# Reordering the first tiles and the input loads of a hybrid attention layer

**Profiler page.** One profiled execution on the slowest core, in us unless ns is written; L12 is line 12 of the kernel. 1 busy time (PEld: TensorE's weight loads), 2 busy tenths in 40 slices (PEclk: granted clock), 3 DMA queues, 4 the chain that ended last, 5 costly groups with the idle time before them and its releaser, 6 DMA issues.

```text
span 1037.3 us, 17403 instructions; the slowest of 8 cores (1028.0 to 1037.3 us)
## 1 busy us (share of the span) xinstructions
PE 964.2 (93%) x5752; PEld 480.8 (46%) x5752; DVE 435.9 (42%) x935; ACT 368.8 (36%) x697; POOL 209.6 (20%) x281
## 2 busy tenths in 40 slices
PE   2698999999887998899998999999999999999998
PEld 0354455444435785444443444444444444444443
DVE  4365566666663664555777312121331212121111
ACT  3365455555445894235675111112000211111000
POOL 1255233333332002432533120000000000010000
PEclk9899999999998999999999999999999999999999
DMA  9999323000017899600322083442288244439391
GB/s 223 242 201 176 62 35 52 11 11 12 11 39 179 184 251 266 128 1 1 53 45 42 1 137 60 68 76 41 51 140 155 51 82 81 72 61 142 71 146 59
DMA packets 66006, 96.46 MB, mean 93 GB/s; under 512 B 28160, under 2 KB 39168, under 8 KB 63744
## 3 DMA queue, kind: packets, MB, share of 16 engines
q0 software_dynamic: 28624, 50.99, 31.7%
q1 hardware_dynamic: 36864, 44.20, 14.6%
q10 hardware_dynamic: 432, 0.16, 0.1%
HBM read 133.74 MB, written 12.58 MB: 141 GB/s over the span
## 4 chain that ended last, share of the span: by engine, by line
PE 78%; DVE 6%; DMA 6%; issue 4%; ACT 4%; DVEq 0%; ACTq 0%; SPq 0%; POOLq 0%
PE psall L721 15%; PE psall L698 14%; PE psall L688 14%; PE psall L382 12%; PE psall L529 5%; DMA arena<-xt 3%; PE psall L593 2%; DVE arena L1074 2%; PE psall L540 2%; PE psall L477 2%; PE psall L495 2%; DMA v_scr<-arena 2%; PE psall L499 2%; DVE arena L1060 2%; PE psall L557 1%
## 5 line engine op out<-in xcount | busy, mean ns | idle before, releaser
L382 PE MATMUL psall<-arena 128*128 128x512 bf16 x1032 | 240.2, 383 | 16.7 <-DVE arena L1074 12.1
L698 PE MATMUL psall<-arena 128*128 128x512 bf16 x704 | 166.3, 379 | 1.9 <-DVE arena L1226 1.9
L688 PE MATMUL psall<-arena 128*128 128x512 bf16 x704 | 166.3, 379 | 0.0
L1288 DVE TENSOR_TENSOR arena<-arena,psall 128x512 bf16<-128x512 f32 x88 | 60.5, 687 | 242.8 <-PE psall L698 239.8
L382 PEld LDWEIGHTS psall<-arena 128*128 128x128 bf16 x1032 | 97.5, 98 | 128.1 <-issue 27.7
L721 PE MATMUL psall<-arena 128*128 128x512 bf16 x704 | 152.4, 379 | 3.1 <-DVE arena L1288 2.1
L983 ACT ACTIVATE arena<-psall 128x512 f32<-128x512 f32 x88 | 52.5, 597 | 254.1 <-PE psall L688 254.1
L721 PEld LDWEIGHTS psall<-arena 128*128 128x128 bf16 x704 | 68.7, 98 | 86.8 <-issue 4.5
L698 PEld LDWEIGHTS psall<-arena 128*128 128x128 bf16 x704 | 68.8, 98 | 85.2 <-issue 2.3
L688 PEld LDWEIGHTS psall<-arena 128*128 128x128 bf16 x704 | 68.9, 98 | 83.1
L1403 POOL TENSOR_TENSOR arena<-arena 128x512 bf16<-128x512 f32 (+1 forms) x72 | 72.2, 1021 | 130.4 <-PE psall L557 63.2
(11 more groups left out here) (115 smaller groups left out, 923.4 us busy)
## 6 DMA issues: line engine op xcount, KB each, us to landing
arena<-w_gu_t POOLq DMA_DIRECT2D x22, 1024.0 KB, 8.7
arena<-w_in_t SPq DMA_DIRECT2D x12, 1024.0 KB, 13.8
arena<-w_d_t POOLq DMA_DIRECT2D x8, 1408.0 KB, 15.0
arena<-xr SPq DMA_DIRECT2D x4, 2048.0 KB, 15.2
outT<-arena SPq DMA_DIRECT2D x32, 256.0 KB, 3.8
arena<-xt POOLq DMA_DIRECT2D x7, 1024.0 KB, 12.9
v_scr<-arena SPq DMA_DIRECT2D x32, 128.0 KB, 3.4
arena<-v_scr SPq DMA_DIRECT2D x4, 1024.0 KB, 6.6
```

Source lines behind the costliest of these rows:

```text
L382: ins = pe.matmul(psb[bank], lhsT=xs(T, kc), rhs=wch[c][:, kc * 512:(kc + 1) * 512], start=kc == 0, stop=kc == 7)
L688: ins = pe.matmul(psb[2 + (2 * n) % 4], lhsT=w[:, kc * 512 + fl * 128: kc * 512 + fl * 128 + 128], rhs=hnh[:, kc * 1024 + t2 * 512: kc * 1 ...
L698: ins = pe.matmul(psb[3 + (2 * n) % 4], lhsT=w[:, kc * 512 + 256 + fl * 128: kc * 512 + 256 + fl * 128 + 128], rhs=hnh[:, kc * 1024 + t2 * ...
L1288: dve.tensor_tensor(out=actv[f][:, t2 * 512:(t2 + 1) * 512], in0=sgb[n % 2], in1=psb[3 + (2 * n) % 4], op=ALU.mult).then_inc(s_act, 1)
```

**Timings so far.**

- time, median of 3 runs: 1038.43 us (1038.39 to 1044.09)
- the profiled execution: its own time: 1038.84 us
- its span on the slowest core (core 6): 1037.3 us
- spans of the eight cores: 1028.0 to 1037.3 us
- PE / DVE / ACT / POOL busy: 93% / 42% / 36% / 20%
- chain that ended last: PE / DVE / DMA / issue / ACT: 78% / 6% / 6% / 4% / 4%

**Reference program.**

```python
xn = rms_norm(x, mix_norm_g)                      # rows of 1024
q, k, v, u = split(xn @ w_in, [1536, 2048, 2560]) # q 3 x 512, k 512, v 512, u 512
q = rope_partial(rms_norm(q, q_norm_g), cos, sin) * 128 ** -0.5
k = rope_partial(rms_norm(k, k_norm_g), cos, sin)
# three dilated windows of attention over k and v, pooling over u, output projection,
# cross-attention into 256 memory tokens, SwiGLU
```

**Patch.** The keys of tiles 0 to 3 come first, then their values. The x blocks of tiles 2 to 11 are asked for at the start without a wait. The position and frequency tables become one load, the first on SyncE's queue. SyncE loads only the four halves for keys and values, the last two of them after x of tile 1 has landed; the other eight are loaded by ScalarE's queue (two each at tiles 4 and 5, one each at tiles 9 to 12) and scaled one a tile at tiles 8 to 15, where they were scaled at tiles 4, 5, 7, 8, 10, 11, 13 and 14.

```diff
-UNITS = []
-for _T in range(32):
+UNITS = [(_T, "k") for _T in range(4)] + [(_T, "v") for _T in range(4)]
+for _T in range(4, 32):
...
+W_SCALED = {8: 4, 9: 5, 10: 6, 11: 7, 12: 8, 13: 9, 14: 10, 15: 11}
...
         def act_program(act):
-            act.dma_start(out=posi, in_=pos_d).then_inc(l_pos, 16)
-            act.dma_start(out=invf, in_=invf_d).then_inc(l_invf, 16)
...
+            def load_w(n):
+                c, hf = W_ORDER[n // 2], n % 2
+                nA, nD, nP = scaled_counts(n - 4)
+                act.wait_ge(s_wA, nA)
+                act.wait_ge(s_wD, nD)
+                if nP:
+                    act.wait_ge(s_wP, nP)
+                act.dma_start(out=wst[n % 4], in_=w_in_d[c, hf]).then_inc(l_wst[n % 4], 16)
+
             def row_rms(T):
...
+                if T >= 4:
+                    act.wait_ge(s_vst, T - 3)
...
                 slot_rest(s)
+                if UNITS[s][1] == "k" and T in (4, 5):
+                    load_w(2 * T - 4)
+                    load_w(2 * T - 3)
+                if UNITS[s][1] == "k" and T in (9, 10, 11, 12):
+                    load_w(T - 1)
                 if s + 1 < NU and UNITS[s][1] == "v" and T < 16:
-                    if T in (4, 5):
-                        scale_w(4 + T - 4, (0, 2))
...
+                    if T in W_SCALED:
+                        scale_w(W_SCALED[T], (0, 2))
...
-            dve.wait_ge(l_pos, 16)
+            dve.wait_ge(l_tab, 16)
             chain(dve.tensor_copy(out=posf, in_=posi))
-            dve.wait_ge(l_invf, 16)
...
             load_x(1)
             load_x(2)
-            pool.wait_ge(l_wst[1], 16)
             load_x(3)
+            load_x(4)
...
-                    if T % 4 == 1 and T // 4 + 2 < 8:
+                    if T % 4 == 1 and 3 <= T // 4 + 2 < 8:
                         load_x(X_OF[4 * (T // 4 + 2)])
...
+            sp.dma_start(out=tab, in_=tab_d).then_inc(l_tab, 16)
             sp.dma_start(out=cols, in_=cols_d).then_inc(l_cols, 16)
-            for n in range(6):
-                load_w(n)
-            load_w(6)
-            load_w(7)
+            load_w(0)
+            load_w(1)
+            sp.wait_ge(l_x[1], 16)
+            load_w(2)
+            load_w(3)
             for T in range(32):
                 store_v(T)
-                if T in (4, 5):
-                    load_w(8 + T - 4)
-                if T in (7, 8):
-                    load_w(10 + T - 7)
```

More of the change, by code:

```diff
@@ L124, in build_program @@
     xr_d = dt("xr", [4, 128, 4096], F32)
-    pos_d = dt("pos", [128, 32], I32)
-    invf_d = dt("invf", [128, 16], F32)
+    tab_d = dt("tab", [128, 48], I32)
     mem_d = dt("memt", [128, 2048], F32)
@@ L199, in build_program @@
         wst = [view(SLAB[i] + 8 * KB, 2048, F32) for i in range(4)]
+        tab = view(12 * KB, 48, I32)
         posi = view(12 * KB, 32, I32)
+        invf = view(12 * KB + 128, 16, F32)
         posf = view(12 * KB + 256, 32, F32)
-        invf = view(12 * KB + 512, 16, F32)
         ang = view(13 * KB, 512, F32)
@@ L264, in build_program @@
         l_wst = [sem(f"l_wst{i}") for i in range(4)]
-        l_cols, l_pos, l_invf, l_gain, l_ident = [sem("l_" + n) for n in ("cols", "pos", "invf", "gain", "ident")]
+        l_cols, l_tab, l_gain, l_ident = [sem("l_" + n) for n in ("cols", "tab", "gain", "ident")]
         l_psc, l_pwf, l_bm, l_edge = [sem("l_" + n) for n in ("psc", "pwf", "bm", "edge")]
@@ L848, in act_program @@
                 slot_rest(s)
-                if s + 1 < NU and UNITS[s][1] == "v" and T < 16:
-                    if T in (4, 5):
-                        scale_w(4 + T - 4, (0, 2))
-                    if T in (7, 8):
[L853 to L857, removed]
+                if UNITS[s][1] == "k" and T in (4, 5):
[3 more added lines that the diff above has]
+                    load_w(T - 1)
+                if s + 1 < NU and UNITS[s][1] == "v" and T < 16:
+                    if T in W_SCALED:
+                        scale_w(W_SCALED[T], (0, 2))
             def den_inverse(c):
@@ L1119, in dve_program @@
                 if UNITS[s][1] == "v" and T < 16:
-                    if T in (4, 5):
[L1121 to L1127, removed]
+                    if T in W_SCALED:
+                        scale_w(W_SCALED[T], (1,))
                     if T == 15:
@@ L1365, in pool_program @@
                 if UNITS[s][1] == "v" and T < 16:
[L1366 to L1369, removed]
+                    if T in W_SCALED:
+                        scale_w(W_SCALED[T], (3,))
                     if T == 8:
@@ L1372, in pool_program @@
                         wload(Bedge, bm_d[:, 1024:1152], l_edge)
[L1373 to L1376, removed]
             slot_rest(NU)
@@ L1471, in load_w @@
                 c, hf = W_ORDER[n // 2], n % 2
[L1472 to L1477, removed]
                 sp.dma_start(out=wst[n % 4], in_=w_in_d[c, hf]).then_inc(l_wst[n % 4], 16)
@@ L1689 @@
         in_maps.append({
-            "xt": xt, "xr": xr, "pos": np.ascontiguousarray(pp.reshape(32, 128).T), "invf": invf, "memt": memt, "cols": cols,
+            "xt": xt, "xr": xr, "tab": np.ascontiguousarray(np.concatenate([pp.reshape(32, 128).T, invf.view(np.int32)], axis=1)), "memt": memt, "cols": cols,
             "gains": gains, "cb": eye, "bm": bm, "masks": masks,
```

**Predicted.** The prediction took DMA transfers, some 100 us of all engines' time, to bound the stretch up to tile 16. Gains of 2.5 + 6 + 4 less 4 us gave 8.5 us, all on the path: 1030 us, range 1021 to 1038.

**Effect.** Change in run time: +1.3%.

The changed kernel takes 1052.82 us (median of 4 runs, 1051.21 to 1054.07); the kernel before took 1038.41 us on the same chip. The ratio is 1.0129, 95% interval 1.0106 to 1.0152: slower by 1.3%, where 1030 us had been forecast.

A forecast was written before the change was run, and what follows sets the result against it.

The forecast's parts named there:

- price for the late weights: Last weights, asked for at tile 12 and wanted at tile 15: some 4 us of waiting, counted against the gains.
- The x of tiles 4 to 7: Before tile 4: x in before TensorE finishes tiles 0 to 3; 7.97 us go, less about 2 for later value weights.
- a bound of 90 us for tile 16: Transfers total some 100 us of all engines' time, so tile 16 can hardly come before about 90 us.
- The wait at tile 16: At tile 16: this wait and the slower matmuls after it go, about 4 us, as stores no longer queue behind weights.
- The table load: At the start: VectorE finishes its angles before the key weights arrive; about 2.5 of the 2.88 us wait go.
- the first wait: TensorE's 14.83 us for the first x: unchanged, since x and key weights share the engines as before.
- The strongest way to end slower: Near 1050 us: late weights beside x of tiles 16 to 23 keep ScalarE waiting from tile 12, some 5 us per half.

**Why the prediction was wrong.**

The prediction was 1030 us, faster by 8.5; the kernel became 14.4 us slower. The main cause is the late asking for the eight query and u halves of `w_in`. Until tile 4 nothing asks for them, so the DMA engines, which had been busy at nine tenths or more in each of the first four slices, had 0.49 of their time filled with packets between 30 and 50 us instead of 1.04 (median of the cores): a gap of some 11 us of all 16 engines' time (20 us times 0.55). The work up to tile 16 needs nearly all that these engines can bring in 100 us, so what they did not carry then came later. The last packet of weights came at 103.6 us instead of 89.4, and tile 17 (the start of its Gram product, median of the cores) at 122.1 us instead of 110.7.

With the early asking and the old tiles of scaling put back, and all else of the change kept, tile 17 came at 110.4 us; the mean span of the cores was 2.3 us above that of the kernel before on the same chip, where the changed kernel's was 13.7 us above on its own. Smaller gaps cost less: some 5 us of gap (share 0.80, with the value weights scaled later) put tile 17 back by 6.3 us, and some 4 us (0.86, with late weights alone in the kernel before) by 4.5. One kernel does not fit: with the weights early and the value weights scaled later there was no gap, and tile 17 still came 2.7 us late.

The step of the prediction that failed is its price for the late weights: some 4 us of waiting at the end, with the bound of the transfers left where it was. Tiles 8 to 17 took 12.3 us more. Point by point:

- *The x of tiles 4 to 7 will be in before TensorE needs it, and the 7.97 us of waiting for it go.* The first half held. The wait was replaced: TensorE stood 11.6 us on the slowest core after the keys of tiles 0 and 1, because VectorE, in program order, scales the value weights ahead of the row sum of tile 1, and the change had made those weights come later; the prediction had put that at about 2 us. Tile 4 began at 47.3 us instead of 45.8. That the scaling stayed at tile 0 on VectorE, in front of work that the new order had moved ahead, stands in the source, and I did not follow it there. With that scaling moved behind the keys, tile 4 began at 41.5 us and tile 17 at 117.0: since the late weights are asked for from tile 4 on, this wait also made the gap longer.
- *The last weights will cost some 4 us of waiting.* This is the step that failed most: tiles 8 to 17 took 58.5 us instead of 46.2, 12.3 us more. I had summed the transfers rightly (two queues, some 100 us of all engines) and taken them as a bound of 90 us for tile 16, but a sum is a bound only if the engines never stand still, and the change itself made them stand still. Asking for weights "when they are needed" moved them out of the one stretch in which the engines would have had nothing else. Nor did the cost show as a wait for these weights: in the lists of waits from 50 to 130 us no engine of the changed kernel waits for one of the eight halves, on any core. It showed as waits for stores of v.
- *The wait at tile 16 goes, since stores of v no longer queue behind weights: 4 us won.* It did not go, and it had been no wait of the whole chip: in the kernel before core 6, the slowest, had it (4.8 us of ScalarE for a store) and core 0 with 0.3 us, the other six not at all. In the changed kernel, with no late weights on their queue, the stores still took 20 and 26 us while weights and x were under way, and ScalarE waited 8.3 to 12.5 us on every core for them. Taking that wait away, by eight buffers instead of four or by one queue for both, left tile 17 at 119.5 and 120.1 us. The Trainium skill, "DMA: Bandwidth & Descriptors", section "Issuing engines are not separate DMA queues", says that transfers from any of the issuing engines run on the same 16 DMA engines and interleave; the run with the late weights on SyncE's queue agrees, with the same ratio of 1.0129.
- *The table load lets VectorE be ready for the first weights: 2.5 of 2.88 us.* The wait was 0.96 to 2.86 us on the eight cores (median 1.4 instead of 2.9), now for the weights. The start won more from the first x, whose first matmul ran at 11.4 us instead of 14.8 (median; on the slowest cores 10.2 and 14.8). I had said that the first wait would stay. With late weights alone in the kernel before it stayed (15.1 us); in all kernels in which the value weights wait for x of tile 1 it came at 11.3 to 12.0 us.
- *The strongest way to end slower* was named as late weights that meet x of tiles 16 to 23, and with 1050 us, close to the 1052.82 measured; the chance of 0.10 was too small for it. But its mechanism held only in part: ScalarE was to wait for each half from tile 12 on, some 5 us each, and it waited for stores of v instead, from tile 10 on, so that the close number is partly luck. The page had the sign of the cost: DMA at nine tenths in each of the first four slices, so that no transfer could be moved back without a gap in front of it.

Not settled: the 2.1 us between tile 17 and the last projection matmul (in part a fall of the granted clock to 1.2 GHz for 3.4 us near 300 us, which several cores of the changed kernel have and no core of the one before) and the 1.6 us in the down projection (on the slowest core a wait of 2.2 us for `w_d`). The first was still there with the weights put back (206.2 us against 203.4, in the changed kernel 205.5), and also with the late weights alone in the kernel before (205.3), so no run tells which part of the change brings it. The tiles of scaling were moved back together with the asking, so their share was not told apart. That eight scalings in a row slow the tiles by themselves is not borne out: with the late weights on SyncE's queue tiles 8 to 13, with one scaling each, followed each other at 4.12 us, as in the kernel before. But a later scaling frees its staging buffer later, and so belongs to the late asking.

**What to carry to other kernels.**

Where the DMA engines are the bound of a stretch, look first at whether they are ever idle in it: a load that is asked for later, to make room for a more urgent one, must still be in the queue by the time the urgent one has landed, or the gap comes back at the end of the stretch (here a gap of some 11 us, and tile 17 late by 11.4). A wait named in the trace (here ScalarE for a store) can be mainly the place where late transfers show: take it away in a run, and see how far the stage's end moves (here 2.6 us of 11.4). And when the order of the work is changed, read the new order on every engine: a step that now waits for a later load holds up all that stands behind it in program order.

**What the runs showed of the hardware.**

A store of v has 512 packets of 256 bytes. In the records of core 1 of the changed kernel such a packet takes 18 ns where the queue is alone or beside weights and 31 ns in stretches in which x is under way too, and a packet of 8 KB of weights about 310 ns; yet the stores took up to 21.6 us on that core, on a queue of their own. While weights were under way on the other queue, only some 120 to 270 of the 256-byte packets passed in 5 us, 1.0 to 1.6 times as many as 8 KB packets (107 to 195). That fits turns between the queues with about as many packets from either. The Trainium skill has such turns in "DMA: Bandwidth & Descriptors", section "Queues, rings and completion order" (round robin between queues, packet by packet); its packets typically hold about 9 to 17 descriptors, and whether the records count the same packets no run here shows. Here a store of small packets on its own queue beside one of large packets was no quicker than on one queue with them: on core 1 the median store took 11.6 us on its own queue and 10.2 us with the late weights on the same one.

During the wait of 11.85 us behind the keys of tiles 0 and 1, the granted clock of core 1 fell to half (1.2 GHz), where it stayed for 10.2 us, into the work behind the wait: the Gram product there took 1.01 us, later ones 0.61. The mean clocks of this core in the changed kernel were 0.83 from 30 to 50 us and 0.91 from 50 to 100 us, where the kernel before had 0.85 and 0.99.
